# Sample attention: cached keys turned in 32x32 blocks on VectorE, scores from 32x32 tiles of TensorE, four key buffers

### What does this kernel compute?

```python
k_past = cache_k[l, page_table].reshape(Bd, past, N_HEADS, 2, QK_DIM)
v_past = cache_v[l, page_table].reshape(Bd, past, N_HEADS, V_DIM)

def _attn_sample(q, k_new, v_new, k_past, v_past, lam):
    s_past = jnp.einsum('bqhmd,bkhmd->bhmqk', q, k_past).astype(F32) * scale
    s_new = jnp.einsum('bqhmd,bkhmd->bhmqk', q, k_new).astype(F32) * scale
    s_new = jnp.where(causal, s_new, -jnp.inf)
    w = _diff_weights(jnp.concatenate([s_past, s_new], axis=-1), lam)
    return (jnp.einsum('bhqk,bkhv->bqhv', w[..., :P], v_past.astype(F32))
            + jnp.einsum('bhqk,bkhv->bqhv', w[..., P:], v_new.astype(F32)))
```

### What does the change do?

Each key page is turned in place by one VectorE transpose, which transposes its 32x32 blocks separately. The key numbers of a head's block c then stand on 32 partitions, once for each group r of 32 cache rows. The scores come from matmuls on 32x32 tiles of TensorE: row group r, column group h (the head), summed over the four blocks c, with 256 columns each, or 128 where a key buffer lies in two runs. The query is replicated on the four row groups once, by sixteen small matmuls and two ScalarE copies during prompt attention, and GpSimd copies the part of a sample into a zeroed tile. The PSUM copies of transposed keys are gone; the probabilities are now copied by ScalarE alone. Keys have four buffers, given to the samples in the order of `KBUF`, and a buffer is refilled when the scores that read it are done. The first half of the output weights is now fetched before the keys of the last sample, and the layer norm's gain is fetched later.

```diff
+NPG_W = NPG * 512
+KBUF = [0, 1, 2, 3, 0, 1, 3, 1]
...
-        kpages = [pages((A_WIN + NPG * W, 8)), pages((A_QZ + NH * SEQ, 4), (A_V1 + NPG * W, 3), (A_BD + W, 1)), pages((A_WIN, 8))]
+        kstarts = [[A_WIN + NPG * W], [A_QZ + NH * SEQ, A_K1], [A_WIN], [A_XL]]
+        kruns = [[area(at, NPG // len(run), W) for at in run] for run in kstarts]
+        kpages = [[run[:, g, :] for run in runs for g in range(NPG // len(runs))] for runs in kruns]
         vpages = [pages((A_V1, 8)), pages((A_V, 8)), pages((A_KN, 4), (A_VN, 4))]
-        assert A_V1 + (NPG + 3) * W <= A_VN and 4 * W <= NH * T and A_QZ + NH * SEQ + 4 * W <= A_X
-        kT = area(A_KT, NH, 1152)
+        assert 4 * W <= NH * T and A_QZ + NH * SEQ + 4 * W <= A_X
+        ktnew = area(A_KTN, NH, TS)
+        qrep = area(A_LN, 4, NB * NH * SD)
+        qcur = area(A_BD + W, NH, 4, 32)
...
+        def last_in_buffer(b):
+
+            return max(e for e in range(b) if KBUF[e] == KBUF[b])
+
+        def uses(b):
+
+            return KBUF[:b + 1].count(KBUF[b])
...
+                elif b == 3:
+                    sp.wait_ge(s_pvp, len(STEPS))
                 else:
-                    sp.wait_ge(s_ktp[1], 4 * (b - 2))
+                    sp.wait_ge(s_sc, last_in_buffer(b) + 1)
                 for g in range(NPG):
-                    sp.dma_start(kpages[b % 3][g], ck[bass.ds(at[g] * PAGE, PAGE), :]).then_inc(s_kin[b % 3], 16)
-
-            for b in range(NB):
+                    sp.dma_start(kpages[KBUF[b]][g], ck[bass.ds(at[g] * PAGE, PAGE), :]).then_inc(s_kin[KBUF[b]][g // 4], 16)
+
+            for b in range(NB - 1):
                 keys(b)
 
 
             wo = A["w_out"][0].rearrange("(k p) n -> p k n", p=P)
-            sp.wait_ge(s_ktp[1], 4 * (NB - 2))
+            sp.wait_ge(s_sc, 3)
             sp.dma_start(wout[:, 0:KD // 2, :], wo[:, 0:KD // 2, :]).then_inc(s_wo[0], 16)
-            sp.wait_ge(s_ktp[1], 4 * (NB - 1))
+            keys(NB - 1)
+            sp.wait_ge(s_sc, 5)
             sp.dma_start(wout[:, KD // 2:, :], wo[:, KD // 2:, :]).then_inc(s_wo[1], 16)
 
+            sp.wait_ge(s_qc, 2 * NB)
+            sp.dma_start(lng, A["ln1_g"][0:1, :].to_broadcast([P, D])).then_inc(s_lng, 16)
...
-                q.wait_ge(s_sc, b)
-                q.wait_ge(s_cst, 3)
-                g.tensor_copy(qcur, qd[:, b, :, :] if isinstance(b, int) else
-                              arena[:, bass.ds(A_QD + b * (NH * 32), NH * 32)].rearrange("p (h c) -> p h c", h=NH)).then_inc(s_qc, 1)
-
+                if b:
+                    q.wait_ge(s_sc, b)
+                else:
+                    q.wait_ge(s_endc, 3)
+                for m in range(2):
+                    g.tensor_copy(qcur[:, :, 2 * m:2 * m + 2, SD * m:SD * m + SD].rearrange("p h c s -> p c h s"),
+                                  qrep[:, 2 * m:2 * m + 2, b * NH * SD:(b + 1) * NH * SD].rearrange("p c (h s) -> p c h s", s=SD)).then_inc(s_qc, 1)
+
+            pool_link(g.memset(qcur, 0.0))
...
+            def replicas(m):
+
+                pe.wait_ge(s_endc, m + 1)
+                for c in range(2):
+                    at = 64 * m + 32 * c
+                    for r in range(4):
+                        last = mm(ps[32 * r:32 * r + 32, 5, c * 256:(c + 1) * 256], ident[:, at:at + 32], qd[:, :, :, SD * m:SD * m + SD], start=True, stop=True)
+                last.then_inc(s_endp, 1)
...
+                if n in (8, 9):
+                    replicas(n - 8)
...
-            def keys_transpose(b, u, g, first=False):
-                if g == 0:
-                    pe.wait_ge(s_kin[b % 3], 16 * NPG * (b // 3 + 1))
-
-                if not (first and g < 2):
-                    pe.wait_ge(s_ktc[g % 2], 4 * b + g // 2)
-                for h in range(NH):
-                    last = tr(ps[:, 3 + g % 2, h * P:(h + 1) * P], kpages[b % 3][g][:, h * P:(h + 1) * P], ident)
-                last.then_inc(s_ktp[g % 2], 1)
-
             def sample_scores(b):
-                pe.wait_ge(s_qc, b + 1)
-                pe.wait_ge(s_exs, b)
-                pe.wait_ge(s_cst, 3)
-                for c in range(3):
-                    pe.wait_ge(s_ktc[0], 4 * b + (2, 3, 4)[c])
-                    pe.wait_ge(s_ktc[1], 4 * b + (1, 3, 4)[c])
+                if b:
+                    pe.wait_ge(s_exs, b)
+                for c in range(2):
                     for h in range(NH):
-                        last = mm(ps[32 * h:32 * h + 32, c, 0:384], qcur[:, h, :], kT[:, h, c * 384:(c + 1) * 384], start=True, stop=True)
+                        mm(ps[32 * h:32 * h + 32, c, 256:288], qd[:, b, h, :], ktnew[:, h, 32 * c:32 * c + 32], start=True, stop=True)
+                pe.wait_ge(s_qc, 2 * b + 2)
+                pe.wait_ge(s_kt4, 4 * b + 4)
+                runs = kruns[KBUF[b]]
+                n = 256 // len(runs)
+                for c in range(4):
+                    for i, run in enumerate(runs):
+                        for h in range(NH):
+                            for r in range(4):
+                                rows_ = slice(32 * r, 32 * r + 32)
+                                last = mm(ps[32 * h:32 * h + 32, r, i * n:(i + 1) * n], qcur[rows_, h, c, :],
+                                          run[rows_, :, h * P + 32 * c:h * P + 32 * c + 32], start=c == 0 and i == 0, stop=c == 3 and i == len(runs) - 1)
                 last.then_inc(s_sc, 1)
...
-            def sample(b, u, first=False, last=False):
-
-                if not last:
-                    keys_transpose(b + 1, 1 - u, 0)
-                    keys_transpose(b + 1, 1 - u, 1)
+            def sample(b, u, first=False):
+
                 if not first:
                     sample_values(b - 1, 1 - u)
-                if not last:
-                    keys_transpose(b + 1, 1 - u, 2)
-                    keys_transpose(b + 1, 1 - u, 3)
-                probs_transpose(b, u, 0)
-                probs_transpose(b, u, 1)
-                if not last:
-                    for g in range(4, NPG):
-                        keys_transpose(b + 1, 1 - u, g)
-                probs_transpose(b, u, 2)
+                for grp in range(3):
+                    probs_transpose(b, u, grp)
                 if first:
                     o_transpose(pe, NT - 2)
                 else:
                     combine(b - 1, 1 - u)
-                if not last:
-                    sample_scores(b + 1)
-
-            for g in range(NPG):
-                keys_transpose(0, 0, g, True)
+                sample_scores(b + 1)
...
-                for h in range(2):
+                for h in (1, 0):
+                    if h == 0 and half == 0:
+                        pe.wait_ge(s_exs, NB)
...
+            def replicas_out(m):
+                act.wait_ge(s_endp, m + 2)
+                a.copy(qrep[:, 2 * m:2 * m + 2, :].rearrange("p c n -> p (c n)"), ps[:, 5, :]).then_inc(s_endc, 1)
...
             def probs(b, grp):
                 act.wait_ge(s_ptp, 3 * b + grp + 1)
-                act.wait_ge(s_cst, 3)
-                act.wait_ge(s_pvs, b)
-                k0, k1 = ((0, 4), None, (8, 9))[grp]
-                a.copy(pT[:, k0:k1, :], ps[:, 5, 0:(k1 - k0) * P].rearrange("p (k c) -> p k c", c=P)).then_inc(s_pta, 1)
-
-            def keys_out(b, g):
-                act.wait_ge(s_ktp[0], 4 * b + g // 2 + 1)
-
-                act.wait_ge(s_sc, b)
-                a.copy(kT[:, :, g * P:(g + 1) * P], ps[:, 3, :].rearrange("p (h c) -> p h c", h=NH)).then_inc(s_ktc[0], 1)
+                if b:
+                    act.wait_ge(s_pvs, b)
+                k0, k1 = ((0, 4), (4, 8), (8, 9))[grp]
+                a.copy(pT[:, k0:k1, :], ps[:, 5 + grp % 2, 0:(k1 - k0) * P].rearrange("p (k c) -> p k c", c=P)).then_inc(s_pta, 1)
 
             def sample(b, u, last=False):
-                if not last:
-                    keys_out(b + 1, 0)
                 act.wait_ge(s_mxs, b + 1)
-                a.activation(pes[u].rearrange("p (c k) j -> p c (k j)", c=3), ps[:, 0:3, 0:384], ACT.Exp,
+                a.activation(pes[u].rearrange("p k (r c) -> p r k c", r=4), ps[:, 0:4, 0:288].rearrange("p r (k c) -> p r k c", c=32), ACT.Exp,
                              bias=coef[:, u:u + 1], accum_out=coef[:, 2 + u:3 + u]).then_inc(s_exs, 1)
                 if last:
                     gelu()
-                else:
-                    keys_out(b + 1, 2)
-                probs(b, 0)
-                if not last:
-                    keys_out(b + 1, 4)
-                    keys_out(b + 1, 6)
-                probs(b, 2)
-
-            for g in range(0, NPG, 2):
-                keys_out(0, g)
...
-            link(v.tensor_copy(kT[:, :, PAST:PAST + TS], kTn[:, :, SEQ:T]))
-            link(v.memset(kT[:, :, PAST + TS:], 0.0))
+            link(v.tensor_copy(ktnew, kTn[:, :, SEQ:T]))
+            link(v.memset(ps[:, 2:4, 256:288], NEG))
...
-            def keys_out(b, g):
-                dve.wait_ge(s_ktp[1], 4 * b + g // 2 + 1)
-                dve.wait_ge(s_sc, b)
```

(92 more changed lines are left out.)

### What does the profiler show before the change?

One profiled execution on the slowest core, in us unless ns is written; L12 is line 12 of the kernel. 1 busy time (PEld: TensorE's weight loads), 2 busy tenths in 40 slices (PEclk: granted clock), 3 DMA queues, 4 the chain that ended last, 5 costly groups with the idle time before them and its releaser, 6 DMA issues.

```text
span 692.2 us, 10941 instructions
## 1 busy us (share of the span) xinstructions
PE 609.8 (88%) x3948; PEld 391.7 (57%) x3948; DVE 267.1 (39%) x566; ACT 158.4 (23%) x321; POOL 104.5 (15%) x189
## 2 busy tenths in 40 slices
PE   6999999997997899999999988998998787778684
PEld 5777677454666577765555455665665443444331
DVE  1562259317546566554536641011011000000267
ACT  2001452125244444450000111111111111111122
POOL 6000000012005344400000021121221111111000
PEclk9999999999999999999999899999999999999887
DMA  9530301228106799960698959999999999999583
GB/s 249 200 133 8 121 1 40 112 90 317 66 0 248 274 326 384 392 220 1 246 424 339 407 197 397 419 414 417 415 416 418 418 418 415 416 419 396 207 306 116
DMA packets 57136, 186.93 MB, mean 270 GB/s; under 512 B 10644, under 2 KB 14740, under 8 KB 48387
## 3 DMA queue, kind: packets, MB, share of 16 engines
q1 hardware_dynamic: 43440, 151.44, 56.8%
q0 software_dynamic: 11328, 29.01, 11.5%
q10 hardware_dynamic: 2322, 5.90, 2.1%
HBM read 176.80 MB, written 18.42 MB: 282 GB/s over the span
## 4 chain that ended last, share of the span: by engine, by line
PE 66%; SPq 11%; DMA 8%; DVE 6%; issue 4%; ACT 3%; ACTq 0%; POOLq 0%; DVEq 0%
PE ps L755 12%; PE ps L1080 11%; PE ps L1004 6%; PE ps L1103 6%; PE ps L804 4%; SPq L410 4%; PE ps L769 4%; SPq L406 4%; DMA arena<-in_w_up_e_dram 3%; PE ps L876 3%; DMA arena<-in_cache_k_dram 3%; SPq L407 2%; PE ps L957 2%; PE ps L1030 2%; PE ps L911 2%
## 5 line engine op out<-in xcount | busy, mean ns | idle before, releaser
L1080 PE MATMUL ps<-arena 128*64 128x256 f32 x1088 | 124.2, 384 | 16.6 <-DMA arena<-in_w_up_e_dram 15.8
L1080 PEld LDWEIGHTS ps<-arena 128*64 128x64 f32 x1088 | 88.8, 138 | 56.9 <-DMA arena<-in_w_up_e_dram 18.5
L1801 DVE TENSOR_TENSOR arena<-ps,arena 128x128 f32<-128x128 f32 x34 | 9.9, 292 | 205.8 <-ACT arena L1346 205.8
L755 PE MATMUL ps<-arena 128*128 128x288 f32 x352 | 85.9, 407 | 0.1
L1103 PE MATMUL ps<-arena 128*64 128x512 f32 x272 | 63.8, 610 | 22.9 <-issue 10.2
L755 PEld LDWEIGHTS ps<-arena 128*128 128x128 f32 x352 | 66.7, 190 | 18.8 <-issue 0.5
L1103 PEld LDWEIGHTS ps<-arena 128*64 128x64 f32 x272 | 22.0, 139 | 53.5 <-issue 53.5
L547 POOL DMA_DIRECT2D arena<-in_cache_v_dram x64 | 34.8, 543 | 59.6 <-issue 37.1
L655 POOL DMA_INDIRECT y_rows<-arena x17 | 17.2, 1012 | 173.0 <-ACT arena L1353 156.6
L1004 PE MATMUL ps<-arena 128*128 128x512 f32 x96 | 42.7, 596 | 0.0
L876 PE MATMUL ps<-arena 128*128 128x128 f32 x256 | 36.2, 280 | 3.6 <-ACT arena L1283 2.1
(11 more groups left out here) (322 smaller groups left out, 774.5 us busy)
## 6 DMA issues: line engine op xcount, KB each, us to landing
arena<-in_w_gate_e_dram SPq DMA_DIRECT2D x34, 1024.0 KB, 16.3
arena<-in_w_up_e_dram SPq DMA_DIRECT2D x34, 1024.0 KB, 23.6
arena<-in_w_down_e_dram SPq DMA_DIRECT2D x34, 1024.0 KB, 24.8
arena<-in_cache_k_dram SPq DMA_DIRECT2D x64, 256.0 KB, 7.9
arena<-in_cache_v_dram POOLq DMA_DIRECT2D x64, 256.0 KB, 7.1
arena<-in_w_in_dram SPq DMA_DIRECT2D x4, 2048.0 KB, 8.7
arena<-in_w_out_dram SPq DMA_DIRECT2D x2, 2048.0 KB, 20.1
x_rows<-arena ACTq DMA_DIRECT2D x8, 512.0 KB, 8.8
```

The lines of the kernel that those rows point to most:

```text
L755: last = mm(ps[:, b + h, 0:HALF], win[n % 2][:, k, m * P:(m + 1) * P], xT[:, k, h * HALF:(h + 1) * HALF], start=k == 0, stop=k == KD - 1)
L1080: last = mm(ps[fh * 64:fh * 64 + 64, u, 0:256], xTm[:, k, u * CAP:(u + 1) * CAP], gu[:, :, k, fh * P:(fh + 1) * P], start=k == 0, stop=k = ...
```

### What were the times without the change?

| what | value |
|---|---|
| median of 3 runs | 694.11 us (693.44 to 696.44) |
| span of the profiled execution | 692.2 us |
| PE busy / DVE busy / ACT busy over the span | 609.8 / 267.1 / 158.4 us |
| maximum over a sample's scores, DVE L1587 | 1358 ns each |
| exponential of a sample's scores, ACT L1289 | 1221 ns each |
| transposes of the probabilities, PE L897, nine a sample, 0.87 us for eight | 273 ns mean |
| product with the values, PE L911, one sample | 2.10 us |
| DVE operation 128x512 between SBUF tiles: L1520 / L1523 | 486 / 752 ns |
| first instruction of the sample stage, PE L876 | at 222.8 us |
| key pages: 64 loads of 256 KB; value pages: 64 loads of 256 KB; output weights: 2 loads of 2048 KB | |
| weight loads of L887, four heads: x4 in | 0.13 us |

### What happened to the run time?

The kernel now needs 3.6% more time.

The changed kernel takes 720.23 us, median of 4 runs (717.87 to 722.16), beside 695.28 us (693.44 to 699.37) for the kernel before on the same chip. The ratio is 1.0364, with a 95% interval of 1.03 to 1.0427: it is slower, by 25 us.

What follows compares the result with a forecast made beforehand. It took DMA transfers, 10.7 us a sample at 391 GB/s, as the bound. Last scores near 292 instead of 300 us, against 1 to 2 us for replicas and output weights, leave 6 us saved: 688 us, range 680 to 698.

Steps and rivals of the forecast that it cites:

- Key transposes and PSUM copies go, and 64 turns of 0.6 us come: Sample stage: TensorE loses 4.5 us of transposes a sample, VectorE half of 22.1 us of copies; turns add 38 us.
- The new scores take about 1.8 us: Scores of a sample: four rounds of 256 columns on sixteen tiles, about 1.8 us, up to 4 us with two-run buffers.
- A sample then takes about 7.4 us of engine time: Sample stage: VectorE 7.5 us, chain from scores to transposes about 7.4 us, both under 10.7 us of transfers.
- near 292 us: End of the sample stage: the last scores were forecast to end near 292 instead of 300 us.
- Transfers bound the stage, and the fourth buffer uses them better: Sample stage: 10.7 us of transfers a sample bound it; keys 3 start before the stage, not some 5 us into it.
- the 18.45 us of the last keys' transfer in the old chain: Old chain at 271.72 us: an 18.45 us wait for the last keys, taken as showing the DMA bound.
- The query replicas cost 1 to 2 us: Against the saving: 1 to 2 us for query replicas and the output weights ahead of the last keys.
- What the stage gains or loses reaches the end of the kernel: After the stage: the first expert weights wait for its end, so its 6 us reach the kernel's end.
- The strongest way to a slower kernel: Scores: 128 to 256 matmul records a sample issue at 30 ns, taking 4 to 8 us; time near 701 us.

### Why was the prediction wrong?

It forecast 688 us, in a range of 680 to 698; the changed kernel took 720.23 us.

The main cause: TensorE runs out of instructions. The changed kernel makes the scores of a sample with 64 or 128 small matmuls in place of 12 and takes away only 32 transposes, so a sample has 227 or 355 matmul records where it had 139 (a float32 matmul is two records, a transpose one), each with its weight load. At every 127 or 128 records (256 instructions), or every second time, TensorE stood idle 0.35 to 4.36 us with nothing to wait for, 23.7 us over the eight samples; before, it had no such piece. From 241 us to the output projection it was busy 58.1 of 87.2 us, where it had been busy 58.9 of 61 us. Each of the thirteen pieces ends 2.2 to 2.7 us after a packet of some 16.5 KB starts on the queue that carries instructions. Two runs show it from both sides. With half of the score tiles left out the idle pieces shrank to 1.6 us and the kernel took 707.18 us. With 64 matmuls of one column added to each of seven samples of the old kernel, 1.28 us of work each time, the idle pieces appeared there too, 20.6 us, and it took 733.38 us for 695.72 us. The granted clock of the stage was then 0.86 for 1.00, which made its matmuls slower by some 11 us. Of the 25 us of the change, leaving out half of the tiles gave back 13 us, and 19.5 us together with another order of the loads.

This rhythm is what the Trainium skill describes in "Runtime: NRT & Kernel Launch", section "Instruction fetch mechanics": instructions come through a FIFO that is refilled in 16 KiB blocks of 256 instructions, by DMA. The trace agrees on the block (0.28 MB in 17 packets, a piece every 127 or 128 pairs). The same section of the Trainium skill calls the cost of a block's boundary mostly hidden. Here the measurement decides otherwise: 23.7 us in thirteen pieces.

Point by point:

- Key transposes and PSUM copies go, and 64 turns of 0.6 us come, 38 us of VectorE in all: right, 40.3 us. With nearly all turns left out the kernel still took 717.3 us.
- The new scores take about 1.8 us, and up to 4 us where a key buffer lies in two runs: this is the step that failed. It priced streamed columns, and the sum has no term for the supply of instructions. Uninterrupted, 128 records of 256 columns took 2.76 us; with the stalls, the scores of sample 5 (256 records) began at 287.3 us and ended at 298.5 us.
- A sample then takes about 7.4 us of engine time, under the 10.7 us of its transfers: right only without the stalls. From the scores of sample 2 to those of sample 3 it took 8.95 us, 1.75 us of them an idle piece; with half of the score tiles left out it took 7.1 us. As it was, the last scores ended at 324.8 us and not near 292 us.
- Transfers bound the stage, and the fourth buffer uses them better: a small part of this came. The keys of sample 3 were issued 1.8 us earlier than before. Then the loads waited for buffers that late scores held: the queue of key loads stood 35.3 us in four waits for scores, and the keys of sample 7 were issued at 298.76 us, just after the scores of sample 5. The DMA share was 0.56 from 240 to 250 us. The prediction took the 18.45 us of the last keys' transfer in the old chain for a wait, but TensorE had stood idle only 0.7 us for key pages. With the stalls nearly gone (half of the tiles left out) the bound does appear: VectorE then waited 12.1 us for the last keys.
- The query replicas cost 1 to 2 us: right, 1.7 us. The prompt's last value product ended 3.4 us later than before (226.5 us for 223.1 us), but 1.8 us of that were there before the replicas, mostly from sixteen matmuls near 165 us that took 5.88 us for 4.69 us; in the run with nearly all turns left out they took 4.15 us, so this varies from execution to execution and is no cost of the replicas. What the sum left out is the clock after the first turns. TensorE stood idle 4.6 us while eight pages were turned, and the granted clock was 0.66 from 230 to 240 us, a mix of the two levels 2.4 and 1.2 GHz, so the first sample's 128 records took 4.5 us for 2.76 us. The first scores ended at 236.8 us for 230.4 us.
- What the stage gains or loses reaches the end of the kernel: right. The stage ended 26.3 us later, and the profiled spans differ by 28.3 us. The other 2 us lie behind it and were not traced.
- The strongest way to a slower kernel was small matmuls that issue at 30 ns each, with 701 us. It looked at the right cost and had the wrong mechanism, and a loss of about 7 us where 25 us were measured: the records issued at 15 to 22 ns (128 in 1.89 us, of 128 columns, or 2.76 us, of 256), and the time was lost between blocks of them.

What the runs leave: with 4.7 us of idle pieces and the loads in another order, but half of the tiles missing, the kernel was still 0.83% slower than before (700.74 us, interval 0.47 to 1.18%). The later first sample, the idle DMA behind it and the lower granted clock (0.51 from 240 to 250 us) are the likely rest; that was only read from the traces. Nor was it separated how much of a stall is the fetch itself and how much is other traffic.

### What carries over to other kernels?

Count TensorE's instructions before splitting a product into tiles. In this kernel, with cache pages being loaded, matmul records with their weight loads ran without a stall at 128 records (one block) in about 9 us (the kernel before); at one block in 5.6 us (163 records in 7.1 us, with half of the tiles) they stalled now and then, and at one in 5.2 us (267 records in the 10.9 us that the work itself takes, the old kernel with small matmuls) in every sample. Tiles that run side by side save columns, not instructions. An idle engine with no releaser, at a constant count of records, is the sign of this. And where a stage is close to its transfer bound, the first sample's lateness is likely to matter, since later loads wait for the buffers that the first samples free (read from the traces here, not tested).

### What did the runs show of the hardware?

- An instruction block is about 16.5 KB, and the stall recurs every 127 or 128 pairs of matmul and weight load. Each of twenty stalls (thirteen in the changed kernel, seven in the old kernel with small matmuls) ended 2.2 to 2.7 us after a packet of the instruction queue started. In the old kernel with small matmuls two blocks took 13.8 to 16.6 us, some 7 to 8 us each; in the changed kernel one took 3.5 to 7.6 us, from stall to stall.
- A long idle piece can cost twice: in the old kernel with small matmuls eight key transposes took 1.97 us for 1.09 us after a piece of 3.07 us, and in the changed kernel the granted clock was 0.59 from 290 to 300 us, the stretch after the piece of 4.36 us began. Stalls are not the only way to a low clock: with half of the tiles left out and no stall until 283 us it was 0.50 from 240 to 250 us.
- The stall is shorter with less other traffic, but doesn't vanish: 1.8 us on average, 1.3 us with five of the sixteen cache loads gone (one run).
- Turning a 128x512 float32 page in 32x32 blocks in place takes VectorE 682 ns, and four in a row 2.49 us; its copies of that shape from PSUM took 690 ns in the kernel before.
- With 32x32 tiles, 32 float32 matmuls (64 records) of 256 columns took 1.96 us and 64 took 2.76 us: twice the tiles side by side weren't free.
